# Mixture-of-experts block: two of eight row additions move to GpSimd, and the row buffer is laid out by rank

**Profiler page.** How to read it: one execution, slowest core, us unless ns; L and a number is a source line. 1 busy time by engine, 2 the same in 40 slices (tenths; PEclk the granted TensorE clock), 3 DMA queues, 4 the chain that set the end, 5 groups by cost and what they waited for, 6 DMA issues and landing times.

```text
span 1150.7 us, 14926 instructions
## 1 busy us (share of the span) xinstructions
PE 1005.8 (87%) x4420; PEld 711.2 (62%) x4420; DVE 739.4 (64%) x1298; ACT 570.2 (50%) x605; POOL 592.7 (52%) x356
## 2 busy tenths in 40 slices
PE   0699998979799899999999999999999999999500
PEld 0587775548654666776667776667766676666300
DVE  4649784642764756756676676677666865666098
ACT  4334135642341555665566665566565566565100
POOL 0223223540221577677767767776677676777100
PEclk9699998989998999999999999999999999999855
DMA  9657761202252589999999998999989989997393
GB/s 320 250 178 250 273 201 46 74 28 83 80 212 87 194 331 367 360 350 368 384 383 359 342 377 329 375 371 374 348 343 346 349 330 351 334 361 271 149 428 119
DMA packets 68903, 318.65 MB, mean 277 GB/s; under 512 B 18640, under 2 KB 19152, under 8 KB 41360
## 3 DMA queue, kind: packets, MB, share of 16 engines
q1 hardware_dynamic: 42096, 267.41, 61.0%
q0 software_dynamic: 23104, 47.50, 11.3%
q10 hardware_dynamic: 3680, 3.46, 1.0%
HBM read 317.25 MB, written 39.85 MB: 310 GB/s over the span
## 4 chain that ended last, share of the span: by engine, by line
PE 79%; DVE 13%; issue 2%; ACT 2%; DMA 2%; POOL 1%; ACTq 0%; SPq 0%; DVEq 0%; POOLq 0%
PE ps L1231 20%; PE ps L1212 11%; PE ps L1214 11%; PE ps L1213 11%; PE ps L946 8%; PE ps L997 7%; DVE yall L1732 3%; PE ps L1147 2%; PE ps L1122 2%; DVE acc L1345 1%; PE ps L1079 1%; PE ps L1053 1%; DMA ada<-in_w_ada_dram 1%; PE ps L1167 1%; DVE rest L1470 1%
## 5 line engine op out<-in xcount | busy, mean ns | idle before, releaser
L582 POOL DMA_INDIRECT hg<-h_rows,idxg x70 | 213.8, 3055 | 139.9 <-DVE idxg L1653 139.6
L824 ACT ACTIVATE whi<-raw 128x2048 fp32r<-128x2048 f32 x136 | 260.6, 1917 | 20.6 <-issue 10.3
L1659 DVE TENSOR_TENSOR wlo<-raw,whi 128x1536 fp32r<-128x1536 f32 x134 | 258.4, 1953 | 11.8 <-ACT whi L824 11.5
L1231 PE MATMUL ps<-rawd,actt 128*128 128x512 f32 x544 | 244.6, 592 | 1.5 <-ACT actt L860 1.4
L1212 PE MATMUL ps<-whi,hthi 128*128 128x512 f32 x544 | 225.4, 414 | 1.9 <-POOL wlo L597 1.9
L1673 DVE TENSOR_TENSOR htlo<-ps,hthi 128x1024 fp32r<-128x1024 f32 x68 | 83.2, 1224 | 205.2 <-ACT hthi L856 205.2
L1214 PE MATMUL ps<-whi,htlo 128*128 128x512 f32 x544 | 213.2, 392 | 0.0
L1213 PE MATMUL ps<-wlo,hthi 128*128 128x512 f32 x544 | 213.0, 392 | 0.0
L597 POOL TENSOR_TENSOR wlo<-raw,whi 128x512 fp32r<-128x512 f32 x134 | 207.6, 1572 | 2.1 <-ACT whi L824 0.3
L866 ACT ACTIVATE ysb<-ps 128x1024 f32<-128x1024 f32 x68 | 69.7, 1024 | 211.1 <-PE ps L1231 211.1
L1231 PEld LDWEIGHTS ps<-rawd,actt 128*128 128x128 f32 x544 | 102.8, 189 | 105.1 <-issue 98.2
(11 more groups left out here) (244 smaller groups left out, 1285.6 us busy)
## 6 DMA issues: line engine op xcount, KB each, us to landing
raw<-in_w_gate_dram SPq DMA_DIRECT2D x68, 1024.0 KB, 7.4
raw<-in_w_up_dram SPq DMA_DIRECT2D x68, 1024.0 KB, 10.4
rawd<-in_w_down_dram SPq DMA_DIRECT2D x68, 1024.0 KB, 12.6
ada<-in_w_ada_dram SPq DMA_DIRECT2D x24, 1024.0 KB, 7.2
yall<-y_rows SPq DMA_DIRECT2D x8, 2048.0 KB, 23.0
wraw<-in_w_in_dram POOLq DMA_DIRECT2D x10, 1024.0 KB, 5.7
woraw<-in_w_out_dram SPq DMA_DIRECT2D x16, 256.0 KB, 2.7
xs<-in_x_dram SPq DMA_DIRECT2D x4, 512.0 KB, 10.9
```

The costliest lines, as they stand in the source:

```text
L582: gp.indirect_dma_start(out=hg[s][:, :, :].rearrange("p k q -> p (k q)"), out_offset=None, in_=h_rows, in_offset=bass.IndirectOffsetOnAxis ...
L824: A(whi[:, s, :, cols], raw[:, s, :, cols], ACT.Copy).then_inc(hi_ok, 1)
L1231: ins = mm(bank(4 + hf), actt[:, k, :], rawd[:, s, k, hf * 512:(hf + 1) * 512], start=(k == 0), stop=(k == KF - 1))
L1659: V.tensor_tensor(wlo[s][:, :, c0:c1], raw[:, s, :, c0:c1], whi[:, s, :, c0:c1].bitcast(F32), ALU.subtract).then_inc(lo_dve, 1)
```

**Old kernel.**

| | us |
|---|---|
| median of 3 runs | 1152.37 (1151.17 to 1152.45) |
| the profiled execution's own time | 1152.37 |
| its span | 1150.7 |
| TensorE busy | 1005.8 (87%) |
| VectorE busy | 739.4 (64%) |
| ScalarE busy | 570.2 (50%) |
| GpSimd busy | 592.7 (52%) |
| the eight transfers of `yall` issued | from 1084.35 on |
| VectorE's first addition of the last stage | at 1091.84 |

**Reference program.**

```python
def moe_ffn(h, w_router, router_bias, w_gate, w_up, w_down, ws_gate, ws_up, ws_down):
    gates = route(h.reshape(B * S, D), w_router, router_bias)   # top 8 of 64, weights sum to 2.5
    def per_seq(args):
        hs, gs = args
        g = jnp.einsum('sd,edf->sef', hs, w_gate)
        u = jnp.einsum('sd,edf->sef', hs, w_up)
        act = jax.nn.silu(g) * u * gs[:, :, None]
        return jnp.einsum('sef,efd->sd', act, w_down)
...
    return routed + shared

        h = rmsnorm(x, g_pre_ffn[l]) * (1.0 + sc2) + sh2
        y = moe_ffn(h, ...)
        x = x + ga2 * rmsnorm(y, g_post_ffn[l])
```

**Change tried.** The row buffer is laid out by rank: the row of token `n` and rank `r` is now `512 r + n`. The tables in the routing that produce the row numbers change with it, by one more VectorE operation on 128 x 256 elements, and the token number is taken from a row number by a mask and no longer by a shift. A transfer of half a tile has now four pieces of 4 KB, one per rank, in each partition, where it had one of 16 KB. In the last stage GpSimd adds rows 4, 5 and 6 of a tile. VectorE adds the shared row and rows 0, 1, 2, 3 and 7, and then GpSimd's sum. ScalarE's early root, which loaded the table of that function, is gone. The product with `ga2` moves behind the factor, the last addition is an instruction of its own on the whole width, and the output is stored by one transfer for each tile.

```diff
-        y_v = y_rows.rearrange("(t p r) n -> t p r n", r=TOPK, p=P)
+        y_v = y_rows.rearrange("(r t p) n -> t p r n", r=TOPK, p=P)
...
             for t in range(TT):
-                for hf in range(2):
-                    cols = slice(hf * 512, (hf + 1) * 512)
-                    sp.wait_ge(out_ok, 2 * t + hf + 1)
-                    sp.dma_start(out[t * P:(t + 1) * P, cols], xs[:, t, cols]).then_inc(out_done, 16)
-            sp.wait_ge(out_done, 16 * 2 * TT)
+                sp.wait_ge(out_ok, t + 1)
+                sp.dma_start(out[t * P:(t + 1) * P, :], xs[:, t, :]).then_inc(out_done, 16)
+            sp.wait_ge(out_done, 16 * TT)
...
-                then(gp.iota(vtab[:, t, :, 0], [[0, COLS]], base=(TT - 1 - t) * P * TOPK, channel_multiplier=0,
+                then(gp.iota(vtab[:, t, :, 0], [[0, COLS]], base=(TT - 1 - t) * P, channel_multiplier=0,
...
-                then(gp.iota(vtab[:, t, :, 1], [[0, COLS]], base=P * TOPK, channel_multiplier=-TOPK,
+                then(gp.iota(vtab[:, t, :, 1], [[0, COLS]], base=P, channel_multiplier=-1,
...
+            for t in range(TT):
+                gp.wait_ge(y_in[2 * t + 1], 16)
+                then(gp.tensor_tensor(yall[:, t, 4], yall[:, t, 4], yall[:, t, 5], ALU.add))
+                gp.tensor_tensor(yall[:, t, 4], yall[:, t, 4], yall[:, t, 6], ALU.add).then_inc(ypool_ok, 1)
...
-            A(root[:, ST_O, 0:1], ones[:, 0:1], ACT.Sqrt).then_inc(root_set, 1)
-            ac.wait_ge(root_set, 1)
             for t in range(TT):
                 ac.wait_ge(ysum_ok, t + 1)
-                A(junk[:, :], yall[:, t, 3, :], ACT.Square, accum_out=stat[:, ST_S, t:t + 1]).then_inc(sumsq, 1)
+                A(junk[:, :], yall[:, t, 0, :], ACT.Square, accum_out=stat[:, ST_S, t:t + 1]).then_inc(sumsq, 1)
                 take_root(ST_S, t, t + 1)
...
+            then(V.tensor_scalar(rank[:, :, :], rank[:, :, :], -float(T), float((TOPK - 1) * T), ALU.mult, ALU.add))
             v.wait_ge(const_ok, 2)
-            V.tensor_scalar(vtab[:, :, 0:E, 2], rank[:, :, :], -1.0, None, ALU.mult)
+            V.tensor_copy(vtab[:, :, 0:E, 2], rank[:, :, :])
...
-                V.tensor_scalar(idxg[s][:, :], col(destr, b), 3, None, ALU.logical_shift_right)\
+                V.tensor_scalar(idxg[s][:, :], col(destr, b), NO_ROW | (T - 1), None, ALU.bitwise_and)\
...
-            def add_rows(t):
-
-                y = yall[:, t, 3, :]
+            for t in range(TT):
+
                 v.wait_ge(y_in[2 * t], 16)
-                then(V.tensor_tensor(y, y, ysh[t][:, :], ALU.add))
-                for r in (0, 1, 2, 4, 5, 6, 7):
+                then(V.tensor_tensor(yall[:, t, 0, :], yall[:, t, 0, :], ysh[t][:, :], ALU.add))
+                for r in (1, 2, 3, 7, 4):
+                    if r == 7:
+                        v.wait_ge(y_in[2 * t + 1], 16)
                     if r == 4:
-                        v.wait_ge(y_in[2 * t + 1], 16)
-                    ins = V.tensor_tensor(y, y, yall[:, t, r, :], ALU.add)
-                    ins.then_inc(ysum_ok, 1) if r == 7 else then(ins)
-                v.wait_ge(ysum_ok, t + 1)
-                then(V.tensor_tensor(yall[:, t, 0, :], y, ga2[:, :], ALU.mult))
-
-            def rows_done(t):
-
+                        v.wait_ge(ypool_ok, t + 1)
+                    ins = V.tensor_tensor(yall[:, t, 0, :], yall[:, t, 0, :], yall[:, t, r, :], ALU.add)
+                    ins.then_inc(ysum_ok, 1) if r == 4 else then(ins)
                 factor(ST_S, D, t, t + 1)
-                for hf in range(2):
-                    cols = slice(hf * 512, (hf + 1) * 512)
-                    V.scalar_tensor_tensor(out=xs[:, t, cols], in0=yall[:, t, 0, cols], scalar=rs[:, ST_S, t:t + 1],
-                                           in1=xs[:, t, cols], op0=ALU.mult, op1=ALU.add).then_inc(out_ok, 1)
-
-            for t in range(TT):
-                add_rows(t)
-                rows_done(t)
+                then(V.scalar_tensor_tensor(out=yall[:, t, 0, :], in0=yall[:, t, 0, :], scalar=rs[:, ST_S, t:t + 1],
+                                            in1=ga2[:, :], op0=ALU.mult, op1=ALU.mult))
+                V.tensor_tensor(xs[:, t, :], xs[:, t, :], yall[:, t, 0, :], ALU.add).then_inc(out_ok, 1)
```

More of the change, by code:

```diff
@@ L333, in block_kernel @@
         y_in = [sem(f"y_in{t}_{g}") for t in range(TT) for g in range(2)]
-        root_set = sem("root_set")
+        ypool_ok = sem("ypool_ok")
         ysum_ok = sem("ysum_ok")
```

**Outcome.** The edit cost 0.93% of the run time.

| | us |
|---|---|
| before, median of 6 runs | 1152.41 (1150.38 to 1155.31) |
| after, median of 6 runs | 1163.66 (1159.15 to 1167.6) |
| ratio after to before | 1.0093, 95% interval 1.0064 to 1.0121 |
| the two profiled executions, device time | 1152.37 and 1166.54 |
| their spans | 1150.7 and 1164.8 |

What follows compares the result with a forecast made beforehand. The prediction took VectorE to set the end after the last expert. Its terms, -4.8 + 0.9 + 4.5 + 1.0 + 0.6, gave +2.2 us; it forecast 1154.8 us, range 1150.0 to 1160.0.

Steps and rivals of the forecast that it cites:

- VectorE sets the end of the last stage, and a tile's work falls from 14.05 to about 12.85 us: After the last expert: two additions per tile leave VectorE, the tail grows; 1.2 us gained per tile, 4.8 us for four.
- GpSimd's additions cost one wait in the first tile, and reading SBUF together "may add a little": Last stage: GpSimd's pair of additions takes 5.8 us, VectorE waits 4.5 us once; shared SBUF reading adds a little, unsized.
- A wait of 4.5 us in the first tile: First tile of the last stage: VectorE's five additions are done at 1099.7, GpSimd's pair at 1104.2, so VectorE waits 4.5 us.
- Later tiles have their pairs in time: Tiles after the first in the last stage: GpSimd's two additions are ready when VectorE needs them, no further wait.
- Rows land 0.9 us later by 4 KB pieces: Row loads of the last stage: 4 KB pieces at 366 GB/s, against 430 before, land the first half about 0.9 us later.
- Table load 1.0 us, whole store 0.6 us: First tile's root table load shows some 1.0 of 1.28 us; the final store of 512 KB, not 256, adds about 0.6.
- The strongest way to the other side: Last stage: faster GpSimd additions cut the wait to 2.5 us, no late rows, table load hidden; 1149.5 us; faster had 0.10.

**Why the prediction was wrong.**

The prediction had the direction, slower, but by 2.4 us (1154.8 us, range 1150 to 1160), where the kernel became 11.25 us slower (1163.66 us). The main cause is that GpSimd's additions held VectorE's two-input instructions back: seven of these were 14.4 us longer than undisturbed, in a last stage that grew by 12.0 us. The prediction's steps:

**VectorE sets the end of the last stage, and a tile's work falls from 14.05 to about 12.85 us.** Right, and a little better: a tile without disturbance took 12.58 us. Four tiles gain 5.9 us, where 4.8 had been forecast.

**GpSimd's additions cost one wait in the first tile, and reading SBUF together "may add a little".** This step failed. The prediction put the term at about 0.2 us, without a reason for the size. A GpSimd addition of 128x1024 float32 takes 2.34 us, and a VectorE instruction with two inputs in SBUF that meets it is held until it ends. Seven of the eight additions met one; the eighth ran while VectorE waited for its sum. The seven VectorE instructions were 14.4 us longer than undisturbed, 2.06 us each, down to a 0.16 us operation on 128x1 that took 2.14 us. Each addition handed over saves VectorE 1.25 us, and each that meets a two-input instruction holds it for 2.06 us. The six collisions behind the first tile's wait delayed VectorE by 12.3 us; without any, the stage would have been some 1.1 us shorter than before, by an estimate from the trace. With only these additions moved and all else as before, the kernel took 1160.09 us against 1152.82, where free running would have given about 1146 by an estimate (8 x 1.25 us of additions less, 3.5 us of waiting more). With them undone in the changed kernel it took 1159.15 us, though VectorE then did 10 us more of additions. With them made for a result that nobody reads it took 1169.71 us; with memsets of about the same length in their place, 1158.93 us. The cause is thus GpSimd's reads of SBUF against VectorE's second input, and not the wait for the result, GpSimd's being busy, or its writes. The two engines need not touch the same tensor: the 128x1 operation that was held reads and writes the factor's small tiles only. The Trainium skill, page SBUF — State Buffer, section "Who interferes with whom", says that a `tensor_tensor` with both inputs in SBUF contends with GpSimd's reads and that a VectorE instruction with at most one SBUF input, outside the two-port modes, does not. The traces agree with both: 3.40 us for an addition of 1.23 us, and 0.15 to 0.16 us for one-input operations beneath a GpSimd addition. So does an instruction of 128x256 with one input in SBUF and one in PSUM, which took 0.66 us beside a GpSimd subtraction and without one.

A VectorE operation of 0.16 us, begun 0.2 us after a GpSimd addition, ended at 1111.15 us, and that addition at 1111.14. The Trainium skill, page SBUF — State Buffer, section "SBUF: two separate sides", calls this an exclusive lock, in which the one that starts first keeps the ports for its whole instruction. The trace agrees with it.

The trace of before had this in it. While the experts' weights are split, a GpSimd subtraction of 4.50 us runs beside the routing:

```profile
342.19 4.50 POOL L615 TENSOR_TENSOR wlo<-raw,whi 128x2048 fp32r<-128x2048 f32 x1 [10.42 <-ACT whi L824]
...
343.29 0.21 DVE L1563 MATCH_REPLACE8 picked<-top,masked 128x64 f32<-128x64 f32 x1
343.53 3.44 DVE L1565 TENSOR_TENSOR sel<-picked,masked 128x256 f32<-128x256 f32 x1
...
347.21 0.42 DVE L1568 TENSOR_TENSOR gates<-scores,sel 128x256 f32<-128x256 f32 x1
```

Two two-input operations of one size took 3.44 us beside GpSimd and 0.42 us after it. The prediction read GpSimd's price from subtractions like this one, and did not look at what they did to VectorE's instructions beside them.

**A wait of 4.5 us in the first tile.** The sum came out right by luck, as its parts were not what was forecast: VectorE waited 2.3 us for GpSimd's sum, because its addition beside GpSimd's had itself been held for 2.2 us. GpSimd's pair took 5.6 us for the 5.8 forecast: an addition is 2.34 us and the second one was held in turn to 3.20. With neither held the wait would have been about 3.6 us.

**Later tiles have their pairs in time.** True, VectorE never waited for GpSimd's sum again, and it did not matter: the other six collisions, 12.3 us, fell into the end of the first tile and into the second, while GpSimd added for the tile ahead. They are not waits on a semaphore, so the view of waits shows none of them; they are inside the length of VectorE's instructions.

**Rows land 0.9 us later by 4 KB pieces.** Too high. From the first transfer's issue to the first addition it was 7.41 us against 7.49 before. The rows then came at 410 GB/s, between the 430 of before and the 366 that the prediction took from a load early in the kernel, and the second half kept VectorE waiting for 0.2 us. By the prediction's own times VectorE would have waited 0.7 us there (four additions done at 1097.7, the rows at 1098.4), which its sum leaves out. With the layout alone changed the kernel took 1154.5 us against 1152.82.

**Table load 1.0 us, whole store 0.6 us.** Right: VectorE waited 1.36 us for the first root where it had waited 0.27, and the end came 3.0 us after VectorE's last instruction where it had come 2.5 us after.

**The strongest way to the other side, near 1149.5 us, if GpSimd added faster, the rows landed as before and the table load were hidden.** The rows did land as before, GpSimd's addition did take 2.34 us, and the table load was not hidden. But the terms do not give that time: with 4.8 us gained, 2.5 us of waiting and 0.6 us of store the sum is -1.7 us, which ends near 1150.7 us.

In all, the stage of the change is 12.0 us longer than before: 14.4 us of lengthened instructions, 2.3 us of waiting, 1.1 us of table load and 0.2 us for the rows, less 5.9 us of work removed.

**What to carry to other kernels.**

Price work that goes to GpSimd beside VectorE by what it takes from VectorE: where both read SBUF and VectorE's instructions have two SBUF inputs, they run one after the other, and here eight additions handed over saved 10.0 us and lengthened VectorE's instructions by 14.4 us. Look for stretches where VectorE is idle or runs one-input instructions: additions that fell mostly into VectorE's wait for a root cost it 0.36 and 0.22 us, and memsets ran for free. To find such collisions, look at lengthened VectorE instructions and not at waits: an operation on a few elements that takes microseconds, or one shape with two durations, is the sign.

**What the runs showed of the hardware that was not expected.**

A VectorE instruction of 0.16 us that starts 0.2 us after GpSimd's addition is held for 2.0 us, and one of 1.23 us that starts 0.02 us after it for 2.2 us: what counts is what is left of GpSimd's instruction, and not the length of VectorE's. VectorE's one-input instructions (0.15 to 0.16 us) and GpSimd's memsets are untouched (5.00 us for four additions beside five memsets). GpSimd is held as well: its second addition took 3.20 us for 2.34 where a VectorE addition was running when it started.
